# Order of transposes and value products in a banded attention on one core

**Trace summary.** How to read it: one execution, slowest core, us unless ns; L and a number is a source line. 1 busy time by engine, 2 the same in 40 slices (tenths; PEclk the granted TensorE clock), 3 DMA queues, 4 the chain that set the end, 5 groups by cost and what they waited for, 6 DMA issues and landing times.

```text
span 1759.9 us, 31040 instructions
## 1 busy us (share of the span) xinstructions
PE 1746.3 (99%) x12738; PEld 1567.5 (89%) x12745; DVE 1332.0 (76%) x1919; ACT 834.2 (47%) x1389; POOL 31.2 (2%) x63
## 2 busy tenths in 40 slices
PE   9999999999999999999999999999999999999999
PEld 7899899887588899899888998998887988998998
DVE  6899488589858898497588974975888788974964
ACT  5446255355835455255354552553424544552652
POOL 0000000023000000000000000000000000000000
PEclk9999999999999999999999999999999999999999
DMA  6333323322031333323323332232355223322331
GB/s 204 108 128 112 97 97 110 127 69 83 2 108 61 116 113 114 101 97 110 107 66 118 112 113 96 97 117 100 113 157 147 97 80 112 120 97 96 111 106 48
DMA packets 74439, 183.22 MB, mean 104 GB/s; under 512 B 23713, under 2 KB 30513, under 8 KB 74305
## 3 DMA queue, kind: packets, MB, share of 16 engines
q1 hardware_dynamic: 72128, 179.02, 31.1%
q0 software_dynamic: 1600, 1.52, 0.3%
q10 hardware_dynamic: 576, 0.79, 0.1%
HBM read 174.35 MB, written 6.29 MB: 103 GB/s over the span
## 4 chain that ended last, share of the span: by engine, by line
PE 97%; DVE 1%; DMA 1%; issue 1%; ACT 0%; SPq 0%; ACTq 0%; DVEq 0%
PE bank L870 36%; PE bank L529 16%; PE bank L531 16%; PE bank L530 16%; PE bank L622 4%; PE bank L627 2%; PE bank L931 1%; PE bank L963 1%; PE bank L907 1%; PE bank L556 1%; PE bank L1029 1%; PE bank L548 1%; PE bank L946 0%; PE bank L596 0%; PE bank L597 0%
## 5 line engine op out<-in xcount | busy, mean ns | idle before, releaser
L529 PE MATMUL bank<-a_hi,w_hi 128*128 128x512 f32 (+1 forms) x912 | 334.8, 367 | 1.1 <-issue 1.1
L530 PE MATMUL bank<-a_lo,w_hi 128*128 128x512 f32 (+1 forms) x912 | 332.8, 365 | 0.0
L531 PE MATMUL bank<-a_hi,w_lo 128*128 128x512 f32 (+1 forms) x912 | 332.8, 365 | 0.0
L1184 ACT ACTIVATE w_hi<-w_raw 128x1024 fp32r<-128x1024 f32 x192 | 202.9, 1059 | 198.4 <-DVE w_raw L1564 159.9
L870 PE MATMUL bank<-x_hi,w_hi 128*128 128x256 f32 x1024 | 290.2, 283 | 0.0
L870 PE MATMUL bank<-x_lo,w_hi 128*128 128x256 f32 x1024 | 289.7, 283 | 0.0
L870 PE MATMUL bank<-x_hi,w_lo 128*128 128x256 f32 x1024 | 289.6, 283 | 0.0
L1556 DVE TENSOR_TENSOR w_lo<-w_raw,w_hi 128x1024 fp32r<-128x1024 f32 x192 | 234.7, 1222 | 27.4 <-ACT w_hi L1184 26.3
L1544 DVE TENSOR_TENSOR w_lo<-w_raw,w_hi 128x1024 fp32r<-128x1024 f32 x142 | 173.7, 1223 | 90.8 <-ACT w_hi L1133 90.4
L1133 ACT ACTIVATE w_hi<-w_raw 128x1024 fp32r<-128x1024 f32 x142 | 146.7, 1054 | 196.1 <-PE bank L531 183.5
L870 PE MATMUL bank<-raw_forms_hi,w_lo 128*128 128x256 f32 x768 | 215.8, 281 | 0.0
(11 more groups left out here) (250 smaller groups left out, 2914.2 us busy)
## 6 DMA issues: line engine op xcount, KB each, us to landing
w_raw<-stream SPq DMA_DIRECT2D x312, 512.0 KB, 3.3
h_resid<-xT SPq DMA_DIRECT2D x8, 256.0 KB, 6.1
qT<-stream SPq DMA_DIRECT2D x8, 256.0 KB, 6.1
u_scratch<-V SPq DMA_DIRECT2D x8, 256.0 KB, 3.3
a_lo<-u_scratch SPq DMA_DIRECT2D x8, 256.0 KB, 3.0
qT<-z_scratch SPq DMA_DIRECT2D x8, 256.0 KB, 5.2
outT<-h_resid SPq DMA_DIRECT2D x10, 128.0 KB, 1.9
z_scratch<-kT SPq DMA_DIRECT2D x2, 256.0 KB, 4.2
```

Of the source, the lines that this page charges most:

```text
L529: nc.tensor.matmul(out, lw[0], lx[0], start=first, stop=False)
L530: nc.tensor.matmul(out, lw[0], lx[1], start=False, stop=False)
L531: return nc.tensor.matmul(out, lw[1], lx[0], start=False, stop=last)
L1184: nc.scalar.activation(units_to(w_hi, pair, split), units_from(pair, split), ACT.Copy).then_inc(s_uhi, 1)
```

**Old kernel.**

| what | value |
|---|---|
| time, median of 3 runs | 1762.67 us (1759.38 to 1766.97) |
| profiled execution, its own time | 1761.76 us |
| its span | 1759.9 us |
| busy share of the span: TensorE, VectorE, ScalarE | 99%, 76%, 47% |
| mean granted TensorE clock | 0.999 |
| transposes (L946), first to last start | 427.5 to 479.0 us |
| value products (L963), first to last start | 429.0 to 482.8 us |
| busy in 447 to 451 us: TensorE, VectorE, ScalarE | 3.84, 3.86, 3.90 of 4.00 us |
| busy in 427 to 431 us: TensorE | 2.53 of 4.00 us |
| granted clock in 427 to 431, 431 to 435, 435 to 439 us | 1.00, 0.58, 0.99 |

**Computes.**

```python
qb = q.reshape(B, nb, BLOCK, N_KV_HEADS, GROUP, HEAD_DIM)
kw = jnp.concatenate([k_prev, kb], axis=2)
vw = jnp.concatenate([v_prev, vb], axis=2)
scores = jnp.einsum('bnqhgd,bnkhd->bnhgqk', qb, kw) * scale
scores = jnp.where(valid[None, :, None, None], scores, -1e30)
probs = jax.nn.softmax(jnp.concatenate([scores, sink], axis=-1), axis=-1)[..., :-1]
out = jnp.einsum('bnhgqk,bnkhd->bnqhgd', probs.astype(vw.dtype), vw)
return out.reshape(B, S, Q_DIM) @ w_o + b_o
```

**Modification.** On TensorE transposes(t) goes ahead of values(t-1), and on ScalarE copy_blocks(t) goes ahead of out_hi(t-1). VectorE's order, the waits and the operations stay as they were.

```diff
                 for t in range(steps):
                     if t + 2 < steps:
                         scores(t + 2)
+                    transposes(t)
                     if t:
                         values(t - 1)
-                    transposes(t)
...
                 for t in range(steps):
                     if 1 < t + 1 < steps:
                         exps(t + 1)
+                    copy_blocks(t)
                     if t:
                         out_hi(t - 1)
-                    copy_blocks(t)
```

**Estimate beforehand.** The prediction took VectorE to bound the steady turns at 3.33 us; a 4.55 us loop would add 11 us, one-block turns 0.9 each for two, last turns 1.6, tail 1.09: together about 16 us, 1779 us, range 1771 to 1790.

**After the run.** The edit cost 0.58% of the run time.

| | kernel before | changed kernel |
|---|---|---|
| time, median of 11 runs | 1762.67 us (1759.38 to 1767.92) | 1772.87 us (1771.89 to 1776.59) |
| span of the profiled execution | 1759.9 us | 1770.4 us |
| busy, VectorE and ScalarE, in 447 to 451 us | 3.86 and 3.90 of 4.00 us | 3.27 and 3.09 of 4.00 us |
| busy, TensorE, in 447 to 451 us | 3.84 of 4.00 us | 3.10 of 4.00 us |
| granted clock in 427 to 431, 431 to 435, 435 to 439 us | 1.00, 0.58, 0.99 | 1.00, 1.00, 1.00 |

The ratio of the changed kernel to the one before is 1.0058 (95% interval 1.0046 to 1.0069): about 10 us slower.

What follows compares the result with a forecast made beforehand.

Steps and rivals of the forecast that it cites:

- VectorE bounds the steady turns: Steady turns of the attention: VectorE's work sets the turn, one normalisation starting 3.33 us after the other.
- earlier transposes gain nothing: Steady turns: moving transposes earlier on TensorE can gain nothing while VectorE's work and order stay.
- much of TensorE's order is slack against VectorE: Steady turns before the change: TensorE is busy 3.84 of 4 us, yet much of its order is slack against VectorE.
- the loop normalisation, transposes, values, move, low part, normalisation: Across VectorE, TensorE and ScalarE: this chain closes within one turn and lengthens it by 1.2 us.
- The way it named to end not slower: VectorE's low part finds slack, the loop stays hidden behind 3.33 us, time remains 1763 us; chance of same 0.10.
- The length of the loop: Steady turns: the loop's operations sum to 4.55 us against 3.33, giving 11 us over nine full intervals.
- the 0.33 us ahead of the value products: On TensorE, inside the loop: 0.33 us of issue ahead of the values, counted after the transposes' 0.60 us of loads.
- The turns with one key block: Turns with one key block, shorter products and copies: about 0.9 us more each, for two of them.
- The last turns and the tail: Last turns, where the output projection partly fills the wait: about 1.6 us; one value product moved into the tail: 1.09 us.
- TensorE would wait about 0.8 us a turn: Steady turns of the changed kernel: TensorE stands waiting about 0.8 us in each turn.
- the clock might fall for it: TensorE's clock could drop after its thinner stretch, as 0.58 in the table, adding up to 10 us more.

**Why the kernel became slower, and where the prediction's sum was off.**

The main cause: the change put the transposes of turn t (TensorE), and the copy of them (ScalarE), ahead of the output of turn t-1, while VectorE still took the low part of that output (a_lo, L1960) before the next normalisation. That closes a loop within one turn: normalisation on VectorE, transposes and value products on TensorE, the move of the output to a_hi on ScalarE, the low part on VectorE, the next normalisation. Its 4.23 us took the place of VectorE's own 3.33 us. With the low part issued one turn later on VectorE up to the last three turns, and nothing else changed, the turn went back to 3.32 us and the kernel from 1772.87 to 1764.4 us; the same edit in the kernel before changed nothing (1762.39 against 1762.52 us).

Point by point:

- That VectorE bounds the steady turns, and that earlier transposes gain nothing: held as far as VectorE goes. Before, its operations follow each other without a wait in 3.33 us. That much of TensorE's order is slack against VectorE was wrong, though it carried no term of the sum. The 3.84 us of 4 in the profile before lack records: the five idle times of 0.16 us that TensorE shows in 439 to 471 us all stand ahead of a mask product (L926) of which the trace has one record out of two; where it has both, there is no idle time. In the changed kernel TensorE's turn without its wait is 4.23 - 0.90 = 3.33 us, no shorter than VectorE's. So by the profile TensorE was as full as VectorE, and that VectorE alone sets the 3.33 us is not shown.

```profile
444.96 0.60 PE L926 MATMUL bank<-mask,ident_b 128*128 128x512 bf16 x2
448.51 0.38 PE L926 MATMUL bank<-mask,ident_b 128*128 128x512 bf16 x1 [0.16 <-issue]
```

- That the loop normalisation, transposes, values, move, low part, normalisation closes and sets the turn: held. With ScalarE's order put back alone the turn was again 4.23 us and the kernel took 1773.5 us. The way it named to end not slower, that the low part finds slack in its turn and the loop stays hidden, did not come about: VectorE waits 0.82 us ahead of the low part.
- That this loop was the only one: incomplete. The copy ahead of the move closes a second loop, 4.12 us by itself; with TensorE's order put back the kernel still took 1773.3 us. In the changed kernel the values decide by about 0.1 us: they end at 451.26 us, while the copy, begun at 450.27, would have let the move start at about 451.19, an estimate from the 0.92 us between the two starts with TensorE's order put back.
- The length of the loop, forecast 4.55 us, measured 4.23 us: this is the step that failed, in size and not in kind. The terms 1.55, 0.11, 0.60 + 0.33, 1.09, 0.05, 0.40, 0.08, 0.34 us came out as 1.54, 0.12, 0.67, 1.09, 0.05, 0.38, 0.04, 0.34. Of the 0.32 us too much, 0.26 come from the 0.33 us ahead of the value products (0.60 + 0.33 against 0.67). In the profile before it stood as idle time of the weight loads, while TensorE's products ran on: the values began at 446.56 us, when the score products, in the row below, were ending (445.49 + 1.14 = 446.63). It was no time of TensorE's path, and behind the transposes it was gone: the loads of the values follow 0.06 us after the last load of the transposes (449.50 + 0.60 to 450.16). Over the nine intervals from turn 4 to turn 13 the loss was 8.1 us and not 11.

```profile
445.49 1.14 PE L931 MATMUL bank<-kT,qT 64*128 64x256 f32 x8
```

- The turns with one key block, forecast 1.8 us (0.9 for each of two, given without a working): in these two executions the start of turn 4 moved by 0.2 us only (439.30 to 439.50). But the profiled execution of the kernel before lost time there to the clock. With 0.58 granted in 431 to 435 us, the score products took 2.08 us in place of 1.14, and 4.10 us passed from turn 2 to turn 3, against 3.05 from turn 3 to turn 4. In the kernel before with the later low part, whose clock was 1.00 there, the same two turns took 3.05 and 3.06 us. Without that loss the term would be about 1.2 us, an estimate from these figures (0.2 + 1.05). The timed executions point the same way: those with a mean granted clock of 1.000 took 1760.3 us in the mean with the kernel before (8 executions) and 1772.4 us with the changed one (3), 12.1 us apart and not 10.2.

```profile
432.26 2.08 PE L931 MATMUL bank<-kT,qT 64*128 64x256 f32 x8
436.14 1.14 PE L931 MATMUL bank<-kT,qT 64*128 64x256 f32 x8
```

- The last turns and the tail, forecast 2.7 us (1.6, given without a working, and 1.09): measured 1.9 together. What the 1.9 us are made of is not shown.
- That TensorE would wait about 0.8 us a turn: measured 0.90. That the clock might fall for it, up to 10 us (a price given without a working): in the profiled execution of the changed kernel it did not. TensorE was busy 3.10 us of 4 through the steady turns, and the granted clock stayed 1.00. It can fall further on: with ScalarE's order changed alone it was 0.86 and 0.71 in 479 to 487 us, behind the steady turns, after TensorE had been idle for 1.89 us.

The forecast terms sum to 15.5 us (11, 1.8, 1.6, 1.09), the measured ones to 10.2 us (8.1, 0.2, 1.9), or about 11.2 with 1.2 for the turns with one key block. Every term was forecast too long and none made up for another; the time came out near the lower end of the range of 1771 to 1790 us.

Why the low part holds the normalisation although they share no data: the exponentials that the normalisation at 452.07 us needs were done at 449.37 us (the last, for the sink, in the row below, 449.15 + 0.22), 2.7 us earlier. VectorE had its own work until 450.91 us (the end of L1942) and then stood idle ahead of the low part until 451.73 us. The Trainium skill, Perfetto Trace Analysis, section "Tensor Engine Instruction (MATMUL, LD_WEIGHTS)", says that ScalarE and VectorE take their instructions strictly in order; the trace agrees, with 0.82 us in which VectorE was idle and the normalisation, whose input was ready, stood behind the waiting low part. The same page of the Trainium skill, section "Optimization Strategy", advises to take the engine that is to be optimised, find its gaps and ask which semaphore ends them; the trace agrees here too, for the one gap that the change made on VectorE (0.82 us ahead of L1960, ended by the move L1447) is the whole loss of a turn but 0.08 us.

```profile
449.15 0.22 ACT L1432 ACTIVATE sink_e<-sink_in 128x4 f32<-128x4 f32 x1
```

**What to carry to other kernels.**

Before moving work ahead on one engine of a pipeline of engines, follow the moved result through the others, and see whether it comes back to the first engine within one turn: the turn is then at least as long as that loop, even where each engine's own work is shorter. Where it does, issue the last link a turn later on the engine that closes the loop; here that took back 8 of the 10 us and cost nothing in the kernel before. Undoing half of a change is no test of it where each half closes a loop of nearly the same length.

**What the runs showed of the hardware.**

Idle time of TensorE's weight loads was not idle time of TensorE here. Ahead of the value products the loads stood idle 0.33 us behind the score products and 0.06 us (450.10 to 450.16) behind the transposes, with the products themselves back to back in both. A short idle time of TensorE can also be a missing record: five times of 0.16 us in the kernel before stood each ahead of a mask product with one record out of two.

The granted clock of the same short stretch, 431 to 435 us, differed between executions, and sorting them by TensorE's busy time just ahead of it does not part the high from the low:

| kernel | TensorE busy in 427 to 431 us | granted clock in 431 to 435 us |
|---|---|---|
| before | 2.53 us | 0.58 |
| before, with the low part a turn later | 2.55 us | 1.00 |
| changed | 2.04 us | 1.00 |
| changed, with the low part a turn later | 1.95 us | 0.62 |
| transposes ahead on TensorE alone | 1.94 us | 0.67 |
| copy ahead on ScalarE alone | 2.96 us | 1.00 |

A mean such as 0.58 is a mixture of the full level (2.4 GHz) and the half (1.2 GHz) within the stretch; eight score products of one shape took 2.08 us in it and 1.14 us in the next one, at 0.99. What decides the level is not shown by these six.
